# Routing stage without filler products, a gather in three parts, and smaller loads and sums, in a one-core block of attention and 32 experts

**Profiler page.** One profiled execution on the slowest core, in us unless ns is written; L12 is line 12 of the kernel. 1 busy time (PEld: TensorE's weight loads), 2 busy tenths in 40 slices (PEclk: granted clock), 3 DMA queues, 4 the chain that ended last, 5 costly groups with the idle time before them and its releaser, 6 DMA issues.

```text
span 1095.6 us, 13355 instructions
## 1 busy us (share of the span) xinstructions
PE 1031.8 (94%) x5340; PEld 509.5 (47%) x5340; DVE 274.8 (25%) x544; ACT 264.6 (24%) x511; POOL 46.9 (4%) x95
## 2 busy tenths in 40 slices
PE   8999999999999999999999999998999998899997
PEld 6979997543434343434343434343433334343433
DVE  5677775211111111111111111111101111111113
ACT  5766665211111111111111111111101111111113
POOL 3062210000000000000000000000000000000000
PEclk9999999999999999999999999999999999999999
DMA  9942699899999999999999999999999999999995
GB/s 328 343 172 78 231 332 374 341 398 434 432 429 434 428 433 429 435 431 432 432 431 432 431 433 433 428 434 432 432 432 431 431 433 433 428 426 427 428 424 242
DMA packets 30568, 431.90 MB, mean 394 GB/s; under 512 B 2955, under 2 KB 4038, under 8 KB 14790
## 3 DMA queue, kind: packets, MB, share of 16 engines
q1 hardware_dynamic: 30224, 431.01, 93.4%
q0 software_dynamic: 240, 0.42, 0.2%
q10 hardware_dynamic: 70, 0.02, 0.0%
HBM read 430.39 MB, written 1.05 MB: 394 GB/s over the span
## 4 chain that ended last, share of the span: by engine, by line
PE 71%; DMA 23%; DVE 4%; ACT 1%; issue 1%; another core or an unknown queue 0%; SPq 0%; DVEq 0%; ACTq 0%
PE psum L1474 67%; DMA ring<-in_w_gu 22%; PE psum L1900 2%; DVE small L1394 1%; DVE small L1384 1%; DVE small L1395 1%; DVE small L1389 1%; ACT small L924 1%; DMA x<-in_x 0%; PE psum L1642 0%; DVE small L1391 0%; PE psum L1884 0%; SPq L541 0%; PE psum L1719 0%
## 5 line engine op out<-in xcount | busy, mean ns | idle before, releaser
L1474 PE MATMUL psum<-ring,x 128*64 128x512 f32 x2048 | 456.0, 599 | 14.8 <-DMA ring<-in_w_gu 14.7
L1474 PEld LDWEIGHTS psum<-ring,x 128*64 128x64 f32 x2048 | 148.3, 138 | 303.7 <-issue 291.0
L1474 PE MATMUL psum<-ring,small 128*64 128x512 f32 (+1 forms) x1056 | 228.3, 586 | 26.0 <-DVE small L1395 25.7
L1384 DVE TENSOR_TENSOR small<-psum,small 128x512 f32<-128x512 f32 x31 | 21.4, 692 | 520.7 <-PE psum L1900 520.7
L1474 PEld LDWEIGHTS psum<-ring,small 128*64 128x64 f32 (+1 forms) x1056 | 71.5, 136 | 169.6 <-issue 127.0
L924 ACT ACTIVATE small<-psum 128x512 f32<-128x512 f32 x62 | 33.6, 594 | 368.0 <-PE psum L1474 368.0
L935 ACT ACTIVATE x<-psum 64x512 f32<-64x512 f32 x62 | 36.6, 591 | 262.6 <-PE psum L1474 261.9
L1474 PE MATMUL psum<-h_hi,w 128*128 128x256 f32 x384 | 78.6, 294 | 0.0
L1474 PE MATMUL psum<-x,small 128*128 128x512 f32 x136 | 65.3, 605 | 0.9 <-DVE x L1426 0.9
L1474 PE MATMUL psum<-small,hn 128*128 128x128 f32 x512 | 64.0, 284 | 0.0
L1474 PEld LDWEIGHTS psum<-small,hn 128*128 128x128 f32 x512 | 62.9, 200 | 0.0
(11 more groups left out here) (249 smaller groups left out, 649.5 us busy)
## 6 DMA issues: line engine op xcount, KB each, us to landing
ring<-in_w_gu SPq DMA_DIRECT2D x48, 4096.0 KB, 40.5
ring<-in_w_down SPq DMA_DIRECT2D x24, 4096.0 KB, 38.6
ring<-in_w_gu SPq DMA_DIRECT2D x29, 2048.0 KB, 48.9
ring<-in_w_down SPq DMA_DIRECT2D x14, 2048.0 KB, 14.3
ring<-in_w_in SPq DMA_DIRECT2D x6, 2048.0 KB, 17.1
ring<-in_w_gu SPq DMA_DIRECT2D x5, 1024.0 KB, 7.7
ring<-in_w_o SPq DMA_DIRECT2D x2, 2048.0 KB, 8.3
ring<-in_w_down SPq DMA_DIRECT2D x3, 1024.0 KB, 34.4
```

Of the source, the lines that this page charges most:

```text
L1384: nc.vector.tensor_tensor(gt, turned_view[0], bias(it, u, 0), ALU.add).then_inc(gate_read, 1)
L1474: return nc.tensor.matmul(o, lhsT, rhs, start=start, stop=stop, skip_group_check=True)
```

**Starting point.**

| what | value |
|---|---|
| time, median of 3 runs | 1094.13 us (1093.85 to 1094.44) |
| time of the profiled execution | 1097.63 us |
| span of the profiled execution | 1095.6 us |
| mean granted TensorE clock | 0.991 |
| TensorE busy (products) | 1031.8 us, 94% |
| VectorE / ScalarE busy | 274.8 us / 264.6 us |
| moved by DMA | 431.90 MB, mean 394 GB/s |
| chain that ended last | PE 71%, DMA 23%, DVE 4% |
| TensorE waiting for VectorE's last step of the activation | 25.7 us in 15 waits |
| TensorE waiting for gate and up weights | 14.7 us in 10 waits |

**Computes.**

```python
def reference(x, ...):                      # x: (1, 256, 1024) float32, one layer
    h = rms_norm(x, g_attn_norm)
    x = x + token_mixer(h, ...)             # forgetting attention and latent attention, gated, @ w_o
    h = rms_norm(x, g_ffn_norm)
    x = x + moe_ffn(h, ...)                 # top 4 of 32 experts
    return rms_norm(x, g_final)

def moe_ffn(t, ...):
    logits = t @ w_router + b_router        # (256, 32)
    top_val, top_idx = lax.top_k(logits, 4)
    top_w = softmax(top_val)
    # each token goes through its 4 experts, and the results are summed with top_w

def expert_ffn(xb, w_gu, b_gu, w_d, b_d):   # w_gu: (1024, 2048), w_d: (1024, 1024), float32
    gu = xb @ w_gu + b_gu
    gate = minimum(gu[..., :1024], 7.0)
    up = clip(gu[..., 1024:], -7.0, 7.0)
    return ((up + 1.0) * gate * sigmoid(1.702 * gate)) @ w_d + b_d
```

**Patch.**

1. The two filler calls of the routing stage (ahead of the count, and ahead of the first gather) are gone.
2. The gather of a pair has three parts. Parts 0 and 1 (feature tiles 0-1 and 2-3) are made where the whole gather was made; part 2 (tiles 4-7) is made inside the first expert of the pair, behind its first chunk of gate and up. The products of up wait for part 1 only.
3. The 13th load's first half is two loads, each released by one of the first two products of that chunk's first tile.
4. The third chunk of gate and up of the last expert comes in two loads with semaphores of their own.
5. The gain `g_attn` is turned alone, between the turns of the two tiles of x; the other vectors, the roots and the products that spread them go behind the first half of the small projection of tile 0.
6. The last sum of x (tile 1, columns 512 to 1023) is made, turned and copied in two pieces.

```diff
@@ -65,7 +65,7 @@
-USES = ([(f"xT{i}", i) for i in range(4)] + [("vecT", 7), ("rT", 6)] + [("small0", 4), ("small1", 5)]
+USES = ([(f"xT{i}", i) for i in range(4)] + [("gT", 7), ("vecT", 7), ("rT", 6)] + [("small0", 4), ("small1", 5)]
         + [(f"qk{i}", 6 + i % 2) for i in range(8)] + [("v0", 0), ("v1", 1)]
@@ -79,7 +79,7 @@
 USES += ([(f"fo{i}", 4 + i) for i in range(4)] + [(f"mo{i}", i) for i in range(4)]
-         + [(f"o{i}", 4 + i) for i in range(4)] + [(f"hT{i}", i) for i in range(4)]
+         + [(f"o{i}", 4 + i) for i in range(4)] + [(f"hT{i}", i) for i in range(4)] + [("hT4", 2)]
          + [("lt0", 0), ("lt1", 1), ("rl0", 0), ("rl1", 1), ("bgT", 0), ("count", 2), ("pos", 3), ("wT", 2)])
@@ -97,7 +97,7 @@
 LAST_HALF = 2 * len(SPLIT) - 1
-LAST_GU = (0, 2, 3, 4)
+LAST_GU = ((0, 2, 4), (0, 2, 3, 4))
 LAST_ROWS = ((0, 2, 4), (0, 2, 3, 4))
@@ -199,6 +199,7 @@
     vec = home(TURN_SLOT, TT * N_SMALL + TT * QK, [P])
+    rest_vec = home(TURN_SLOT, TT * N_SMALL + TT * QK + P, [P])
@@ -276,6 +277,7 @@
     x_here = [sem(f"x_here{t}") for t in range(TT)]
+    g_here = sem("g_here")
     vec_here = sem("vec_here")
@@ -286,7 +288,7 @@
     gfin_here = sem("gfin_here")
-    last_gu_here = [sem(f"last_gu_here{k}") for k in range(3)]
+    last_gu_here = [[sem(f"last_gu_here{h}{k}") for k in range(2 + h)] for h in range(2)]
     last_down_here = [[sem(f"last_down_here{h}{k}") for k in range(2 + h)] for h in range(2)]
@@ -342,6 +344,7 @@
     x_kept = sem("x_kept")
+    last_sum = sem("last_sum")
     down_bias_here = sem("down_bias_here")
@@ -365,8 +368,8 @@
     p_ready = sem("p_ready")
-    gather_done = sem("gather_done")
-    xg_front = sem("xg_front")
+    gathered = [sem(f"gathered{i}") for i in range(3)]
+    xg_here = [sem(f"xg_here{i}") for i in range(2)]
     xg_back = sem("xg_back")
@@ -587,8 +590,10 @@
         sp.dma_start(ysb[0:NE, :], b_down[0]).then_inc(down_bias_here, 16)
-        sp.wait_ge(half_chunk_used, 1)
-        load_half(AHEAD, 0, half_chunk_here)
+        for q in range(2):
+            sp.wait_ge(half_chunk_used, q + 1)
+            part = slice(SLOT // 4 * q, SLOT // 4 * (q + 1))
+            sp.dma_start(expert_slot(AHEAD)[:, part], weights(AHEAD // PER_E, 0)[:, part]).then_inc(half_chunk_here, 16)
         sp.wait_ge(chunk_done, last_in_slot(AHEAD) + 1)
@@ -599,13 +604,13 @@
                 load_pair(n, it)
-        for n in range(2 * AHEAD + turns * BODY, NE * PER_E - 3):
+        for n in range(2 * AHEAD + turns * BODY, NE * PER_E - 4):
             sp.wait_ge(chunk_done, last_in_slot(n) + 1)
             load_expert(n)
-        for n in range(NE * PER_E - 3, NE * PER_E):
+        for n in range(NE * PER_E - 4, NE * PER_E):
             sp.wait_ge(chunk_done, last_in_slot(n) + 1)
             src = weights(NE - 1, n % PER_E)
-            ends, here = (((LAST_GU, last_gu_here),) + tuple(zip(LAST_ROWS, last_down_here)))[n - (NE * PER_E - 3)]
+            ends, here = tuple(zip(LAST_GU + LAST_ROWS, last_gu_here + last_down_here))[n - (NE * PER_E - 4)]
             for k, (lo, hi) in enumerate(zip(ends, ends[1:])):
@@ -698,11 +703,11 @@
     def _(act):
-        act.dma_start(vec[0:8, :], g_attn[0].rearrange("(k p) -> k p", p=P)).then_inc(vec_here, 16)
-        act.dma_start(vec[8:10, :], g_q_a[0].rearrange("(k p) -> k p", p=P)).then_inc(vec_here, 16)
-        act.dma_start(vec[10:11, :], g_kv_a[0:1, :]).then_inc(vec_here, 16)
-        act.dma_start(vec[11:27, :], b_merge[0].rearrange("b (k p) -> (b k) p", p=P)).then_inc(vec_here, 16)
-        act.dma_start(vec[27:35, :], g_ffn[0].rearrange("(k p) -> k p", p=P)).then_inc(vec_here, 16)
+        act.dma_start(vec[0:8, :], g_attn[0].rearrange("(k p) -> k p", p=P)).then_inc(g_here, 16)
+        act.dma_start(rest_vec[0:2, :], g_q_a[0].rearrange("(k p) -> k p", p=P)).then_inc(vec_here, 16)
+        act.dma_start(rest_vec[2:3, :], g_kv_a[0:1, :]).then_inc(vec_here, 16)
+        act.dma_start(rest_vec[3:19, :], b_merge[0].rearrange("b (k p) -> (b k) p", p=P)).then_inc(vec_here, 16)
+        act.dma_start(rest_vec[19:27, :], g_ffn[0].rearrange("(k p) -> k p", p=P)).then_inc(vec_here, 16)
         act.wait_ge(consts, 3)
@@ -725,7 +730,7 @@
-        was_read(act, "vecT")
+        was_read(act, "gT")
         for i in (2, 3):
@@ -805,6 +810,8 @@
         split_hi(7, (0,))
+
+        was_read(act, "vecT")
@@ -892,10 +899,11 @@
-            act.wait_ge(gather_done, pair * 2 + 1)
-            for k in range(4):
-                nc.scalar.activation(xg[:, k, :], up_bank[:, k * P:k * P + P], ACT.Copy, scale=gain[:, k:k + 1])\
-                  .then_inc(xg_front if k == 3 else act_step, 1)
+            for i, b in ((0, turn_bank), (1, up_bank)):
+                act.wait_ge(gathered[i], pair + 1)
+                for k in (2 * i, 2 * i + 1):
+                    nc.scalar.activation(xg[:, k, :], b[:, k * P:k * P + P], ACT.Copy, scale=gain[:, k:k + 1])\
+                      .then_inc(xg_here[i] if k % 2 else act_step, 1)
@@ -997,15 +1005,11 @@
         dve.wait_ge(consts, 2)
-        for t in range(TT):
-            mean_square(t, t)
-        for t in range(TT):
-            rsqrt(t, t)
-            nc.vector.tensor_scalar(diag[:, t, :], ident[:, :], tiny[:, 6 + t:7 + t], None, ALU.mult)\
-              .then_inc(diag_ready, 1)
-        bank_full(dve, "vecT")
-        nc.vector.tensor_copy(vecT[:, :], bank[7][:, 0:35]).then_inc(read[7], 1)
-        was_read(dve, "vecT")
+        mean_square(0, 0)
+        bank_full(dve, "gT")
+        nc.vector.tensor_copy(vecT[:, 0:KT], bank[7][:, 0:KT]).then_inc(read[7], 1)
+        mean_square(1, 1)
+        was_read(dve, "gT")
         for i in (0, 1):
@@ -1013,6 +1017,13 @@
             n[0] += 1
+        for t in range(TT):
+            rsqrt(t, t)
+            nc.vector.tensor_scalar(diag[:, t, :], ident[:, :], tiny[:, 6 + t:7 + t], None, ALU.mult)\
+              .then_inc(diag_ready, 1)
+        bank_full(dve, "vecT")
+        nc.vector.tensor_copy(vecT[:, KT:35], bank[7][:, 0:35 - KT]).then_inc(read[7], 1)
+        was_read(dve, "vecT")
@@ -1237,6 +1248,14 @@
             bank_full(dve, f"o{i}")
+            if i == 3:
+                for q in range(2):
+                    at = slice(256 * q, 256 * q + 256)
+                    nc.vector.tensor_tensor(x[:, 1, 512:1024][:, at], bank[7][:, at], x[:, 1, 512:1024][:, at], ALU.add)\
+                      .then_inc(last_sum, 1)
+                dve.wait_ge(last_sum, 2)
+                dve.sem_inc(read[7], 1)
+                return
             nc.vector.tensor_tensor(x[:, t, c:c + 512], bank[4 + i][:, :], x[:, t, c:c + 512], ALU.add)\
@@ -1276,7 +1295,11 @@
         add_residual(3)
-        turned_back_half(1)
+        for name, c in (("hT3", 0), ("hT4", 1)):
+            bank_full(dve, name)
+            nc.vector.tensor_copy(sumT[1][:, 4 + 2 * c:6 + 2 * c, :],
+                                  bank[BANK[name]][:, 0:256].rearrange("p (k s) -> p k s", k=2))\
+              .then_inc(read[BANK[name]], 1)
         mean_square(1, 3)
@@ -1313,7 +1336,7 @@
-            dve.wait_ge(gather_done, pair * 2 + 2)
+            dve.wait_ge(gathered[2], pair + 1)
             nc.vector.tensor_tensor(xg[:, 4:8, :], turn_bank.rearrange("p (k s) -> p k s", k=4),
@@ -1334,7 +1357,6 @@
         dve.sem_inc(up_read, 1)
-        take_gather(0)
         bank_full(dve, "wT")
@@ -1355,6 +1377,7 @@
             redone = rounds > 1
+            take_gather(0)
             if redone:
@@ -1495,19 +1518,25 @@
             pe.wait_ge(x_here[t], 16)
+            if t:
+                pe.wait_ge(g_here, 16)
+                filled("gT", nc.tensor.transpose(bank[7][:, 0:KT], vec[0:KT, :], ident[0:KT, 0:KT]))
             for i in range(4):
...
                     filled(f"xT{i}", ins)
-        pe.wait_ge(vec_here, 16 * 5)
-        filled("vecT", nc.tensor.transpose(bank[7][:, 0:35], vec[0:35, :], ident[0:35, 0:35]))
-        pe.wait_ge(consts, 3)
-        pe.wait_ge(diag_ready, TT)
-        for t in range(TT):
-            ins = mm(bank[6][:, t * P:t * P + P], ones[:, :], diag[:, t, :])
-        filled("rT", ins)
+        def turn_roots():
+            pe.wait_ge(vec_here, 16 * 4)
+            take_bank(pe, "vecT")
+            filled("vecT", nc.tensor.transpose(bank[7][:, 0:35 - KT], rest_vec[0:35 - KT, :],
+                                               ident[0:35 - KT, 0:35 - KT]))
+            pe.wait_ge(consts, 3)
+            pe.wait_ge(diag_ready, TT)
+            for t in range(TT):
+                ins = mm(bank[6][:, t * P:t * P + P], ones[:, :], diag[:, t, :])
+            filled("rT", ins)
@@ -1520,6 +1549,8 @@
                     filled(f"small{t}", ins)
+                elif t == 0:
+                    turn_roots()
         pe.wait_ge(consts, CONSTS_PE)
@@ -1720,12 +1751,24 @@
+        def turn_last_sum():
+
+            for name, c in (("hT3", 0), ("hT4", 1)):
+                take_bank(pe, name)
+                pe.wait_ge(last_sum, c + 1)
+                for k in range(2):
```

(50 more changed lines are left out.)

**After the run.** New time over old: 1.0106, so slower.

| what | before | after |
|---|---|---|
| time, median | 1094.29 us (4 runs) | 1105.83 us (4 runs, 1105.35 to 1106.42) |
| ratio | | 1.0106, 95% interval 1.0089 to 1.0124 |
| profiled execution: time, span | 1097.63 us, 1095.6 us | 1106.42 us, 1104.4 us |
| TensorE waiting for gate and up weights | 14.7 us in 10 waits | none |
| TensorE waiting for VectorE's last step of the activation | 25.7 us in 15 waits | 50.8 us in 30 waits |

The kernel is 11.5 us slower.

A forecast was written before the change was run, and what follows sets the result against it. The prediction took the weights stream, its start and TensorE's work behind it to set the end. Terms of -0.9, +0.8 and +0.8 us summed to +0.7 us, forecast 1094.7 us, no change, range 1091.5 to 1097.0 us.

The forecast's parts named there:

- the end is set by the stream of weights: From about 225 us on, weights stream at some 430 GB/s without pause; its start and TensorE's work behind it set the end.
- TensorE would need 1.5 us more per pair: Half the gather, 1.97 us, moves into even experts, where nothing hides it; TensorE needs some 1.5 us more per pair.
- this would cost 0.8 us early and 0.8 us late: The longer pair costs about 0.8 us of starving early in the stream, and last chunks start about 0.8 us later.
- the late term: Waits of 1.09 and 0.98 us at 1014 and 1068 us vanish; the last chunks start about 0.8 us later.
- the early term: Early, where the stream has under a microsecond of backlog, the longer pair costs about 0.8 us of starving.
- the routing stage would give 0.9 us: Before the first expert: no fillers, early turn of g and split sum offer 3 us; 0.9 us counted given the low clock.
- fillers or not: In the routing stage, the granted clock is at 1.2 GHz from 189.1 to 195.9 us, with or without the fillers.
- the split last load would gain nothing: In the last expert, both late waits for weights vanish and last chunks start later, so splitting the load gains nothing.
- the +0.7 us: Sum of the forecast's terms: -0.9 us from the start, +0.8 us early and +0.8 us late.
- the stronger start with the split load: Clock recovers by 193 us, no early starving: start 2.2 us sooner, split last load pays 1 us, about 1091.3 us.

**Why the prediction was wrong.**

The forecast was 1094.7 us, no change, in a range of 1091.5 to 1097.0 us; the kernel took 1105.83 us against 1094.29 us.

The main cause is the gather. Its second half (16 products) was taken out of the odd expert, where it ran beside VectorE's activation, and put into the even expert, among its products of gate and up, where it fills no wait: every pair of experts takes 2.1 us more of TensorE. With the gather alone put back, the changed kernel took 1094.92 us against 1094.61 us; with the gather alone changed, the kernel before took 1105.26 us against the same 1094.61 us.

- **That the end is set by the stream of weights: this step failed.** It held before: TensorE waited 14.7 us for gate and up weights, all of it from 690 us on. It was carried over to the changed kernel without asking whether TensorE would still catch up with the stream. After the change no such wait is left. The stream ends between 1080 and 1085 us as before, but the last down products end at 1093.92 us and not at 1085.09.
- **That TensorE would need 1.5 us more per pair: right in kind, too small.** A pair took 54.10 us before, where it did not wait for weights, and 56.21 us after, 2.1 us more (means). Taking half of the gather out of the odd expert saves only 0.12 us, since the down products there started 3.86 us behind the first product of the gather before (408.27 - 404.41) and 3.74 us after (413.73 - 409.99). The prediction had 0.5 us, because it put the activation that hides the gather at 3.4 us; its rows don't show that figure. The even expert pays 2.08 us and not 1.97.
- **That this would cost 0.8 us early and 0.8 us late: the late term missed the result.** The early one was about right: between 240 and 300 us the stream moved 424 GB/s and not 432, 1.1 us of transfer time. Late, the extra time of all pairs has added up. Over the 14 pairs from the first odd expert to the last but one it is 29.5 us (14 times 56.21 - 54.10). Against it stood 20.3 us of slack, which is the 777.7 us that the 14 pairs took before, less 14 times 54.10. So 9.2 us came out. The prediction looked at two single waits, 1.09 us and 0.98 us at 1014 and 1068 us, and took them for all the slack there was to lose at the end, and for a loss that the next wait would reset. But when the debt is larger than all waits together, no wait is left to reset it.
- **The slack itself was to be had from the profile before.** TensorE's pair was 54.10 us where it did not wait; from 690 us on, where it did, four starts behind a wait lay 58.30 to 58.32 us apart (751.67, 809.98, 868.30 and 926.60 us), which is the stream's own pace. TensorE at 56.2 us is still faster than that pace. It loses all the same, because before, with the ring's weights ahead of it, TensorE met no wait for weights until 693 us, and only the waits behind that could absorb anything. With 8 products moved (a pair of 55.27 us) the debt of 16.4 us stayed under 20.3 us, 5.0 us of waits were left, and the kernel lost 2.0 us, about half of which the early term explains.
- **That the routing stage would give 0.9 us: not borne out, and not settled by the traces.** The first odd expert's turn (the transposes of its gate and up results on TensorE) came at 240.32 us and not 241.07, 0.75 us sooner, but 2 us of moved products lie ahead of it by then. With the gather put back the same turn came at 238.47 us, 2.6 us sooner, and the time was still the same within 0.14%. The trace of before is of an execution 3.3 us above its median, with the low clock from 189.1 to 195.9 us. With the gather alone changed and both fillers in place the clock stayed up, against the prediction's "fillers or not"; they took 1.16 us each and not 2.07, and the turn came at 239.05 us, sooner than in the changed kernel. So the two traces differ by their clocks as well as by the change, and what the stage gave is not shown.
- **That the split last load would gain nothing: right for the changed kernel.** From the turn in the last but one expert to the copy of the last product, the kernel before took 37.00 us (1048.14 to 1085.14) and after 35.98 us (1057.99 to 1093.97): the wait of 0.98 us is gone. With the gather alone changed and the load not split it took 35.79 us, so the wait is gone because TensorE comes late, and not by the split. Where the stream still set the end, with the gather put back and the load split, it took 36.42 us: there the split is worth 0.6 us.
- **The sums.** From the median of 1094.13 us the +0.7 us give 1094.8 us and not 1094.7, and the stronger start with the split load 1090.9 us and not 1091.3. Neither matters beside a miss of 11 us.

The sum of the spans closes: -0.75 us (start), +9.2 us (14 pairs), +1.4 us (the next expert, 30.79 us and not 29.36), -1.0 us (end), 8.8 us in all. What the timed runs show beyond it, 2.7 us, is the 3.3 us by which the profiled execution of before lay above its median, less the 0.6 us of the one after.

The Trainium skill, "SBUF — State Buffer", section "A bandwidth-pool intuition that's wrong (but worth ruling out)", has it that HBM is almost always the end-to-end bottleneck. Here the stream of weights from HBM set the pace in the last third of the kernel before (whether HBM itself or the path from it is the limit, no run shows); after the change no wait for weights is left, and the measurement decides.

**What to carry to other kernels.**

When two resources are close (here a pair of experts at 54.10 us of TensorE against 58.3 us of weights, with a ring of 24 MB between them), add up the slack over the whole loop and set it against the extra time times the number of turns; a single wait near the end says nothing about either. Work that fills a wait is nearly free where it is and costs in full where it goes (taking it out saved 0.12 us, putting it in cost 2.08 us), so move it only to another wait. A test with half and with double the moved work shows a threshold at once: 2.0, 11.5 and 40.9 us for 8, 16 and 32 products (the last in a single run).

**What the runs showed of the hardware.**

- One core read its weights from HBM at 431 GB/s on average from 260 to 1060 us, in the kernels before and after (429 to 431 in all seven kernels). The Trainium skill, "SBUF — State Buffer", section "A bandwidth-pool intuition that's wrong (but worth ruling out)", gives 432 GB/s measured between the DMA engines and SBUF, and by that the trace agrees; it gives about 358 GB/s from HBM to one core, as the half of what a stack gives to two; here one core ran alone, and the trace shows 431.
- A wait for weights can cost more than the wait. In the kernel before, three waits of 2.24 to 2.57 us were each followed by 32 products that took 8.78 us or more and not 7.09, with a granted clock of 0.73 and 0.93 in the two windows from 750 to 760 us, behind the first of them. A fourth wait of 2.24 us, and all of 1.23 us or less, were followed by 7.09 us. It is not the length of the wait alone: with the gather put back all four waits of 2.22 to 2.55 us were followed by 8.78 us, and without the fillers two of 2.56 and 2.21 us were, and two of 2.55 and 2.56 us were not. From the kernel before:

```profile
751.67 8.79 PE L1474 MATMUL psum<-ring,x 128*64 128x512 f32 x32 [2.57 <-DMA ring<-in_w_gu]
...
809.98 8.78 PE L1474 MATMUL psum<-ring,x 128*64 128x512 f32 x32 [2.24 <-DMA ring<-in_w_gu]
...
868.30 8.78 PE L1474 MATMUL psum<-ring,x 128*64 128x512 f32 x32 [2.34 <-DMA ring<-in_w_gu]
...
926.60 7.09 PE L1474 MATMUL psum<-ring,x 128*64 128x512 f32 x32 [2.24 <-DMA ring<-in_w_gu]
```

  So some 5 us of the 20.3 us of slack (three times 1.69) were lower clock and not wait.
- The low stretch of the routing stage is not the same from one execution to the next: 189.1 to 195.9 us in the profile of before, none at all in the kernel with only the gather changed, whose program for TensorE is the same up to the first gather, fillers included (from 188.9 to 191.2 us there). The Trainium skill, "TensorE: Matmul & The Clock Gate", section "What's actually happening", says that the number of products that run at the low clock, from the start of a kernel, varies from run to run; the two traces show such a difference in the middle of a kernel.
